# Asking for the u rows one round ahead, pair by pair with the v rows, in an expert-retrieval decoder

**Trace summary.** The page is one execution under the profiler, slowest core; times in us unless marked ns, Lnnn a source line. Parts: engine busy times, 40 slices in busy tenths (PEclk is TensorE's granted clock), DMA queues, the critical chain, the costliest instruction groups (busy, mean ns, idle before and its releaser), DMA issues.

```text
span 1615.1 us, 18050 instructions
## 1 busy us (share of the span) xinstructions
PE 1096.4 (68%) x5265; PEld 611.2 (38%) x5265; DVE 1060.4 (66%) x2633; ACT 753.7 (47%) x2538; POOL 1029.0 (64%) x1030
## 2 busy tenths in 40 slices
PE   7986777786876577765667668786667746444445
PEld 7974454353453144422233335343225313111111
DVE  2658978665675895865575688675557596767442
ACT  2224446454436453365543643535543747444442
POOL 0006766766666775667765777567776777777772
PEclk9999898887898799977787789888889878667778
DMA  9878999999999999999999999999999999999997
GB/s 346 317 327 315 409 411 412 410 412 409 412 411 410 409 407 411 414 409 409 409 413 412 408 391 410 412 412 409 409 411 391 392 409 409 409 410 409 410 409 280
DMA packets 163299, 641.50 MB, mean 397 GB/s; under 512 B 18522, under 2 KB 18818, under 8 KB 151170
## 3 DMA queue, kind: packets, MB, share of 16 engines
q0 software_dynamic: 147456, 536.94, 83.6%
q1 hardware_dynamic: 15746, 103.43, 15.8%
HBM read 639.24 MB, written 1.05 MB: 396 GB/s over the span
## 4 chain that ended last, share of the span: by engine, by line
DMA 33%; PE 24%; POOL 22%; issue 9%; DVE 7%; ACT 4%; POOLq 0%; ACTq 0%; DVEq 0%; PEldq 0%
DMA v_ring<-in_v,idx_all 28%; PE acc L1617 11%; POOL u_ring L473 9%; POOL v_ring L473 9%; PE bank L1355 4%; DMA u_ring<-in_u,idx_all 4%; PE bank L1359 3%; DVE u_ring L967 2%; PE bank L1333 2%; POOL w_ring L473 2%; POOL arena L473 2%; PE bank L1567 2%; DMA arena<-in_v,idx_all 1%; ACT ez L1235 1%; ACT diag L1243 1%
## 5 line engine op out<-in xcount | busy, mean ns | idle before, releaser
L1617 PE MATMUL acc<-v_ring,diag 128*64 128x512 f32 x1536 | 462.1, 751 | 293.7 <-DMA v_ring<-in_v,idx_all 202.5
L473 POOL DMA_INDIRECT u_ring<-in_u,idx_all x448 | 457.5, 1021 | 278.6 <-issue 134.5
L473 POOL DMA_INDIRECT v_ring<-in_v,idx_all x448 | 449.4, 1003 | 239.0 <-PE acc L1617 121.3
L967 DVE SCALAR_TENSOR_TENSOR u_ring<-u_ring,xrep 128x1024 f32<-128x1024 f32 x336 | 397.7, 1225 | 274.1 <-DMA u_ring<-in_u,idx_all 269.2
L1617 PEld LDWEIGHTS acc<-v_ring,diag 128*64 128x64 f32 x1536 | 134.0, 169 | 598.2 <-issue 329.0
L1026 ACT ACTIVATE arena<-bank 128x512 f32<-128x512 f32 (+1 forms) x58 | 31.0, 552 | 366.5 <-PE bank L1355 185.9
L1238 ACT ACTIVATE act_w<-ez,gz 128x1 f32<-128x1 f32 x512 | 170.3, 380 | 8.5
L1235 ACT ACTIVATE ez<-zz,z 128x1 f32<-128x1 f32 x512 | 170.3, 379 | 8.6
L1230 ACT ACTIVATE zz<-z 128x2 f32<-128x2 f32 x256 | 49.9, 195 | 177.0 <-DVE u_ring L967 121.4
L1617 PE MATMUL acc<-arena,xrep 128*64 128x512 f32 x256 | 74.7, 739 | 82.2 <-DMA arena<-in_v,idx_all 78.2
L1617 PE MATMUL acc<-v_ring,xrep 128*64 128x512 f32 x256 | 72.6, 715 | 79.8 <-DMA v_ring<-in_v,idx_all 79.5
(11 more groups left out here) (179 smaller groups left out, 1395.2 us busy)
## 6 DMA issues: line engine op xcount, KB each, us to landing
w_ring<-in_wall SPq DMA_DIRECT2D x80, 1024.0 KB, 8.4
u_ring<-in_u,idx_all POOLq DMA_INDIRECT x448, 14.3
v_ring<-in_v,idx_all POOLq DMA_INDIRECT x448, 14.2
kept<-in_wall SPq DMA_DIRECT2D x6, 1024.0 KB, 12.7
u_ring<-in_wall SPq DMA_DIRECT2D x4, 1024.0 KB, 10.0
arena<-in_wall SPq DMA_DIRECT2D x3, 1024.0 KB, 10.7
h<-in_x SPq DMA_DIRECT2D x2, 512.0 KB, 8.6
xrep<-in_gains SPq DMA_DIRECT2D x2, 512.0 KB, 14.2
```

The costliest lines, as they stand in the source:

```text
L473: nc.gpsimd.indirect_dma_start(out=ring[:, r, :], out_offset=None, in_=table, in_offset=bass.IndirectOffsetOnAxis(ap=idx_all[:, at:at + 1] ...
L967: ins = V.scalar_tensor_tensor(out=ring[:, r, :], in0=ring[:, r, :], scalar=1.0, in1=token_rows(first + n)[r % PACK], op0=ALU.mult, op1=AL ...
L1617: ins = M(acc[half(r % PACK), s], diagonal((first + n) * RING + r), ring[:, r, s], start=False, stop=last and q + PACK == RING)
```

**Old kernel.**

- time, median of 3: 1617.62 us (1617.32 to 1619.14)
- the profiled execution's own time: 1616.86 us
- its span: 1615.1 us
- busy: PE, DVE, ACT, POOL: 1096.4, 1060.4, 753.7, 1029.0 us
- mean granted TensorE clock: 0.839 of full speed
- moved: 641.50 MB, mean 397 GB/s
- of that the gathered rows (GpSimd's queue): 536.94 MB, 83.6% of 16 engines' span

**Reference program.**

```python
def peer(h, norm_g, w_q, sub_keys, u, v):        # 8 heads, 16 experts each: 128 per token
    xn = rmsnorm(h, norm_g)
    q = (xn @ w_q).reshape(T, PEER_HEADS, PEER_DKEY)
    s1, s2 = q[..., :half] @ sub_keys[0].T, q[..., half:] @ sub_keys[1].T
    ...                                          # top 16 of each, top 16 of their sums
    experts, gates = ...                         # (T, 128) row numbers and softmax weights
    z   = einsum('td,ted->te', xn, u[experts])   # u, v: 16384 rows of 1024 per layer
    act = gelu(z) * gates
    return einsum('te,ted->td', act, v[experts])
```

**Patch.** GpSimd's order of requests. Before, in the first three phases all 8 tiles of u of a round were asked for and then all 8 of v; in the last phase the 8 of u of the next round and then the 8 of v of the present one. Now, in all phases, a pair of u tiles of round n and a pair of v tiles of round n-1 take turns. Waits, rings and transfers of each request are the same.

```diff
             u_rows(0)
-            v_rows(0)
-            for n in range(1, LAST):
-                u_rows(n)
-                v_rows(n)
-            u_rows(LAST)
-            for n in range(LAST, PHASES * ROUNDS):
-                if n + 1 < PHASES * ROUNDS:
-                    u_rows(n + 1)
-                v_rows(n)
+            for n in range(1, PHASES * ROUNDS):
+                for q in range(HELD):
+                    u_rows(n, (q,))
+                    v_rows(n - 1, (q,))
+            v_rows(PHASES * ROUNDS - 1)
```

**Estimate beforehand.** The prediction took the DMA transfers, full at about 410 GB/s, to bound the kernel from 160 us on. It summed 1617.6 + 25 (heavy steps) + 3 (start) to about 1645 us, range 1616 to 1700.

**Effect.** The kernel now needs 10.7% more time.

| | before | after |
|---|---|---|
| time, median | 1617.9 us (1617.32 to 1619.14) | 1790.99 us (1785.5 to 1794.73) |
| ratio, 95% interval | | 1.1066 (1.1036 to 1.1096) |
| span of the profiled execution | 1615.1 us | 1787.0 us |

A forecast was written before the change was run, and what follows sets the result against it.

The forecast's parts named there:

- heavy steps: First three phases: a sixth to a seventh of about 36 steps, each some 5 us of dry DMA; 25 us.
- the start: Start of the first phase: first v request waits for VectorE's first pair, 139.6 instead of 136.62; 3 us more.
- the transfers bound the kernel: From 160 us to the end: DMA full at about 410 GB/s; at most some 4 us could come back.
- VectorE meets TensorE's last step some 10 us less finished: VectorE's waits for ScalarE at 337.79 and 364.69, 3.57 and 4.11 us, would become about 14.
- a slack: Sixteen rows in flight, about 20 us of transfers: a use up to some 17 us late costs nothing.
- The strongest way to a better time: Steps fit the slack, later v rows find diagonals ready, the 1230 to 1270 dip closes: 1615 us; faster 0.1.

**Why the prediction was right in direction and wrong in size.**

The main cause of the measured loss: the change asks for u one round ahead of v but leaves TensorE's mixer and routing steps behind the v rows and VectorE's and ScalarE's behind the u rows. TensorE's steps thereby fall behind those of the two engines that wait for them, u pairs are handed back late, and GpSimd, which asks for everything in order, stops. The number that shows it: with u one round ahead in whole rounds the kernel took 1793.2 us, and with nothing moved but TensorE's steps, to ahead of its v rows, 1621.4 us, within 4 us of the kernel before. In the changed kernel itself the same move gave back 145 of 173 us, and VectorE's waits for ScalarE and TensorE in the first three phases, 29 us before and 351 us in the changed kernel, went back to 26.

The forecast was a loss of 28 us by the same lag: 25 us for heavy steps and 3 us for the start. The way and the chain of waits came as forecast; the size did not.

- That the transfers bound the kernel, so that little could be won, was right. At 409 to 412 GB/s there was nothing to win, and the last phase, which kept its rate, took 317.8 us of requests before and 319.0 after.
- That VectorE meets TensorE's last step some 10 us less finished was right in kind and somewhat high for one step. Two of VectorE's waits for ScalarE, 3.57 and 4.11 us, were to become about 14; they became 9.39 and 9.89. At another step TensorE's part came 11.2 us after the start of VectorE's wait instead of 3.3, and that wait grew from 8.40 to 16.49 us.
- That the first v request would wait for VectorE's first pair, for 3 us more, was right as a wait: GpSimd stopped 3.58 us there. What that one stop cost the kernel was not tried.
- The step that failed is the count and price of the heavy steps: a sixth to a seventh of about 36 steps, thus five or six, with 5 us of dry transfers each, 25 us in all. In the first three phases GpSimd stopped for VectorE 24 times for more than 1 us, on average 8.9 us, the longest 19.04; before there were 5 such stops, 3.7 us on average. These waits grew by 195 us. Two terms were not in the sum: GpSimd's waits for TensorE, 114 us before, fell by 95, and its requests took 59 us longer in all.
- Behind that stands a slack that was too large and was taken as fixed. The forecast let every use be 17 us late for nothing, since sixteen tiles, some 20 us of transfers, would be in flight each time. A request landed 14 us after its issue in the kernel before, and 7 us after it in the changed kernel. Why the queue stayed so short is argued and not tried: GpSimd needs 0.94 us and 0.30 us of issue for a tile, 1.24 us, and the transfers took one in about 1.28 us (0.524 MB at 410 GB/s), so a stop is made up for only slowly, and the next finds less in the queue.
- The strongest way to a better time was that v rows a round later find their diagonals ready and the steps fit the slack. It was half right. TensorE's weight loads did wait less for diagonals, 154.6 instead of 268.8 us, but the steps did not fit.

Taking turns pair by pair was not named as a cost. In the changed kernel it added nothing that shows (1793.2 us without, in one execution, 1791.0 with). Once the steps were moved it cost 25 us (1646.4 against 1621.4), and with u and v of the same round 59 us, where the v rows landed before ScalarE had made their weights (TensorE's matmuls waited 273.6 us for diagonals, 90.9 before).

Open: whole rounds ahead put most v rows still later than the change does, and yet cost no more. In both orders the last v pair of a round stands at the same place in the queue, and TensorE's step begins behind that pair. The traces fit this: with whole rounds VectorE waited 467 instead of 351 us for ScalarE and TensorE, but 10 instead of 122 us for its u rows, together 477 and 473, and GpSimd's waits for VectorE came to 216 and 214 us. By these sums VectorE began its waits earlier and ended them no later; that the place of the last pair decides was not tried. How much of the loss the longer requests make by themselves was not tried either.

**What to carry to other kernels.**

Where several engines share steps and each does its step behind its own part of a streamed round, a distance between two streams is also a distance between the engines' steps. Here, moving one stream's requests needed the steps moved with it, or GpSimd, which asks in order, stopped for the engine that came last. With both moved the order of whole rounds cost 4 us, with only the requests moved 176, with only the steps moved 44. Before counting on slack in a queue, look at the time from issue to landing (14 us here where 20 were assumed, and 7 once GpSimd had to stop) and at how much faster than the transfers the requester is (1.24 against 1.28 us a tile here).

**What the runs showed of the hardware.**

GpSimd's requests took 0.94 us when nothing lengthened them, and up to 2 us when they began during one of VectorE's u multiplies with both inputs in SBUF (`xrep`). Three places of the timelines, the first before and the other two after:

```profile
617.66 1.22 DVE L967 SCALAR_TENSOR_TENSOR u_ring<-u_ring,xrep 128x1024 f32<-128x1024 f32 x1
...
618.86 0.94 POOL L473 DMA_INDIRECT u_ring<-in_u,idx_all  x1 [0.31 <-issue]
```

```profile
637.12 1.21 DVE L963 SCALAR_TENSOR_TENSOR u_ring<-u_ring,xrep 128x1024 f32<-128x1024 f32 x1
637.17 1.97 POOL L473 DMA_INDIRECT v_ring<-in_v,idx_all  x1 [0.30 <-issue]
```

```profile
632.39 1.28 DVE L963 SCALAR_TENSOR_TENSOR u_ring<-u_ring,xrep 128x1024 f32<-128x1024 f32 x1
632.42 0.94 POOL L473 DMA_INDIRECT u_ring<-in_u,idx_all  x1 [0.30 <-issue]
```

Over the whole trace of the changed kernel, of the 132 requests that began in the first 0.8 us of such a multiply, 113 took over 1.3 us; of the 91 that began later in one, 4 did; and of the 156 that began beside a u multiply whose tokens lay in PSUM, none. Before, the figures are 57 of 69, 3 of 238 and 0 of 162: there most requests began near the end of VectorE's instructions, and 74 of 1024 were long instead of 132.

The long requests all ended at the same place: each of the 113, and of the 57 before, 0.8 us after the end of the multiply that it began in. A request that begins late in a multiply is thus lengthened by little. Of the 19 short ones in the changed kernel, 18 began within 0.04 us of the multiply's start, as in the third place above. They kept to their 0.94 us, and the multiply took 1.27 to 1.29 us instead of 1.21 to 1.23.

The Trainium skill, SBUF — State Buffer, section Who interferes with whom, says that a VectorE instruction with two SBUF inputs contends with a GpSimd instruction that reads SBUF, that one with at most one SBUF input (outside the two-port modes) does not, and that issue order decides who blocks. The trace agrees on all three points: 113 of 132 requests were long beside two SBUF inputs and 0 of 156 beside one, and which of the two was lengthened went by when the request began, 0.04 us into the multiply being about the border.
